# Causal attention with normalised probabilities, values as the stationary operand, two heads on the array's column halves

## The diff under test

The row sums are inverted one item at a time, and VectorE multiplies the probabilities in SBUF by them before TensorE turns them. The product with the values takes the values (128 keys x 64) as the stationary operand and the turned probabilities (128 queries) as the moving one, two heads into the two partition halves of one bank, so a tile's eight heads come out as columns. The four banks are split into `ohi` and `olo` inside the pipeline. `heads3` and its transposes are gone. Four bank uses fewer are planned, so that the rotation is shifted from there on; the bank of `ranks` in the experts' part is set to 7.

```diff
@@ -809,7 +809,7 @@
         attn_count = [0]
         heads_count = [0]
 
-        def attn_units(name, heads, keys, by_tile=False, lag=1, together=1, last_first=False, grouped=False):
+        def attn_units(name, heads, keys, by_tile=False, lag=1, together=1, last_first=False, grouped=False, columns=None):
 
             items = [(h + i, t, keys(t)) for h in range(0, heads, together) for t in range(NT) for i in range(together)]
             if by_tile:
@@ -819,7 +819,11 @@
             out = heads_count[0]
             attns[name] = dict(items=items, base=base, lag=lag, together=together, group=group, out=out)
             attn_count[0] += len(items)
-            heads_count[0] += len(items) // group
+            heads_count[0] += len(items) // (1 if columns else group)
+            if columns:
+                split = turn_count["split"]
+                turns[columns] = dict(tiles=len(items) // group, depth=KH, halves=1, normalise=False, **turn_count)
+                turn_count["split"] += len(items) // group
             for i in range(len(items) + 2 * lag):
                 n = base + i
                 if i < len(items) and i % together == 0:
@@ -828,10 +832,12 @@
                 if lag <= i < len(items) + lag:
                     banks.plan(f"{name}/t{i - lag}", (probs_turned, n - lag + 1))
                 j = i - 2 * lag
+                out_bank = f"{columns}/{j // group}.0" if columns else f"{name}/o{j // group}"
                 if j >= 0 and j % group == 0:
-                    banks.plan(f"{name}/o{j // group}", (heads_out, out + j // group + 1), hold=grouped)
+                    read = (cols_lo, split + j // group + 1) if columns else (heads_out, out + j // group + 1)
+                    banks.plan(out_bank, read, hold=grouped)
                 if j >= 0 and grouped and j % group == group - 1:
-                    banks.release(f"{name}/o{j // group}")
+                    banks.release(out_bank)
                 yield
 
         def two_of(t):
@@ -877,6 +883,62 @@
                                                start=b == 0, stop=b == keys // P - 1)
                     if j % group == group - 1:
                         banks.filled(ins, f"{name}/o{j // group}")
+                yield
+
+        def pe_attn_columns(pe, name, columns, factors, v, probs, probs_t):
+
+            items, base, lag, group, divided = (attns[name][n] for n in ("items", "base", "lag", "group", "out"))
+            for i in range(len(items) + 2 * lag):
+                if i < len(items) and i % attns[name]["together"] == 0:
+                    pe_scores(pe, name, i, factors)
+                j = i - 2 * lag
+                if j >= 0 and j % 2 == 1:
+                    _, t, keys = items[j]
+                    pe.wait_ge(probs_turned, base + j + 1)
+                    if j % group == 1:
+                        out = banks.open(pe, f"{columns}/{j // group}.0")
+                    at = j % group // 2 * P
+                    for b in range(keys // P):
+                        for m in (j - 1, j):
+                            ins = nc.tensor.matmul(out[half(m % 2), at:at + P], v(items[m][0], b), probs_t[m % (lag + 1)][:, b * P:(b + 1) * P],
+                                                   start=b == 0, stop=b == keys // P - 1, skip_group_check=True)
+                    if j % group == group - 1:
+                        banks.filled(ins, f"{columns}/{j // group}.0")
+                j = i - lag
+                if 0 <= j < len(items):
+                    _, t, keys = items[j]
+                    pe.wait_ge(heads_out, divided + j + 1)
+                    acc = banks.open(pe, f"{name}/t{j}")
+                    for b in range(0, keys, P):
+                        ins = nc.tensor.transpose(acc[:, b:b + P], probs[j % (lag + 1)][:, b:b + P], ident)
+                    banks.filled(ins, f"{name}/t{j}")
+                yield
+
+        def dve_attn_columns(dve, steps, name, scale, band, masked, peaks, sums, probs, split):
+
+            items, base, lag, group = (attns[name][n] for n in ("items", "base", "lag", "group"))
+            for i in range(len(items) + 2 * lag):
+                if 1 <= i <= len(items):
+                    dve.wait_ge(probs_made, base + i)
+                    inverted = steps.mark(nc.vector.reciprocal(peaks[:, 31 + i:32 + i], sums[:, i - 1:i]))
+                if i < len(items):
+                    _, t, keys = items[i]
+                    n = base + i
+                    acc = banks.take(dve, f"{name}/s{i}")
+                    if i >= 2:
+                        dve.wait_ge(probs_made, n - 1)
+                    off = (NT - 1 - t) * P
+                    nc.vector.scalar_tensor_tensor(out=masked[i % 2][:, 0:keys], in0=acc[:, 0:keys], scalar=scale,
+                                                   in1=band[:, off:off + keys], op0=ALU.mult, op1=ALU.add).then_inc(scores_in, 1)
+                    dve.wait_ge(scores_in, n + 1)
+                    nc.vector.tensor_reduce(peaks[:, i:i + 1], masked[i % 2][:, 0:keys], AX_X, ALU.max, negate=True).then_inc(peak_made, 1)
+                if 1 <= i <= len(items):
+                    steps.after(inverted)
+                    own = probs[(i - 1) % (lag + 1)][:, 0:items[i - 1][2]]
+                    nc.vector.tensor_scalar(own, own, peaks[:, 31 + i:32 + i], None, ALU.mult).then_inc(heads_out, 1)
+                j = i - 2 * lag
+                if j >= 0 and j % group == group - 1:
+                    next(split)
                 yield
 
         def dve_attn(dve, steps, name, scale, band, masked, peaks, sums, heads):
@@ -915,8 +977,8 @@
                                             ALU.mult).then_inc(heads_out, 1)
                 yield
 
-        def act_attn(act, name, masked, peaks, sums, probs, probs_t):
-            items, base, lag = (attns[name][n] for n in ("items", "base", "lag"))
+        def act_attn(act, name, masked, peaks, sums, probs, probs_t, split=None):
+            items, base, lag, group = (attns[name][n] for n in ("items", "base", "lag", "group"))
             for i in range(len(items) + 2 * lag):
                 if i < len(items):
                     h, t, keys = items[i]
@@ -932,6 +994,9 @@
                     if j >= lag + 1 and attns[name]["group"] == 1:
                         banks.take(act, f"{name}/o{j - lag - 1}")
                     nc.scalar.activation(probs_t[j % (lag + 1)][:, 0:keys], acc[:, 0:keys], ACT.Copy).then_inc(probs_turned, 1)
+                j = i - 2 * lag
+                if split and j >= 0 and j % group == group - 1:
+                    next(split)
                 yield
 
 
@@ -2246,7 +2311,6 @@
         sig_ga_first = sb("sig_ga_first", [P, 2, T], at=put.at[0] - 4096)
         sig_glu = put("sig_glu", [P, KH, T])
         conv_sq = sb("conv_sq", [P, KH, T], at=put.at[0] - 8192)
-        heads3 = sb("heads3", [P, NT, H], at=put.at[0] - 8192)
         uhi = put("u_hi", [P, KH, T], F32R)
         ulo = put("u_lo", [P, KH, T], F32R)
 
@@ -2332,8 +2396,8 @@
             for hf in range(2):
                 yield from wide_units(f"pw.{hf}.0", 4, lambda j, hf=hf: (merged_made, 4 * hf + j + 1))
 
-        in_turn(attn_units("fox", NHEAD, lambda t: (t + 1) * P, by_tile=True, lag=2, together=2, last_first=True, grouped=True), beside_fox_units())
-        plan_turn("foxo", NT, KH, normalise=False)
+        in_turn(attn_units("fox", NHEAD, lambda t: (t + 1) * P, by_tile=True, lag=2, together=2, last_first=True, grouped=True,
+                           columns="foxo"), beside_fox_units())
         for i, n in enumerate(GATE_A[2:4]):
             plan_wide(n, 2, lambda j, i=i: (ga_sig, 4 + 2 * i + j + 1))
         for hf in range(2):
@@ -2373,8 +2437,7 @@
             pe.wait_ge(fox_in, 12)
             pe.wait_ge(fox_lo, 8)
             pe.wait_ge(forget_dve, 8)
-            in_turn(pe_attn(pe, "fox", fox_factors, lambda h, b: fv[:, b, half(h)], probs3, probst3), pe_beside_fox(pe))
-            in_turn(pe_turn(pe, "foxo", lambda t: heads3[:, t, :], fox_heads_ready))
+            in_turn(pe_attn_columns(pe, "fox", "foxo", fox_factors, lambda h, b: fv[:, b, half(h)], probs3, probst3), pe_beside_fox(pe))
             for n in GATE_A[2:4]:
                 pe_wide(pe, n)
             columns_ready(pe, "foxo")
@@ -2396,9 +2459,6 @@
             pe.wait_ge(conv_lo, KH)
             for hf in range(2):
                 yield from pe_wide_steps(pe, f"pw.{hf}.0", acts=(uhi, ulo))
-
-        def fox_heads_ready(eng, t):
-            eng.wait_ge(heads_out, attns["fox"]["out"] + NT)
 
         def act_phase3(act):
             make_hi(act, act_slab, slab_no["glu_gate1"] + 1)
@@ -2447,11 +2507,10 @@
                     nc.scalar.activation(merged[:, 2 * i + j, :], acc[:, :], ACT.Sigmoid).then_inc(gate_sig, 1)
                 make_hi(act, act_slab, slab_no[n] + 1 + SPLIT)
             act.wait_ge(conv_lo, KH)
```

(13 more changed lines are left out.)

## The program it belongs to

```python
def fox_attention(q, k, v, logf):
    B, T, H, dh = q.shape                      # 1, 512, 8, 64
    nb = T // Q_BLOCK                          # Q_BLOCK = 128
    scale = dh ** -0.5
    c = jnp.cumsum(logf, axis=1).transpose(0, 2, 1)
    ...
    def block(args):
        q_i, c_i, i = args
        s = jnp.einsum("bhqd,bhkd->bhqk", q_i, kh).astype(jnp.float32) * scale
        s = s + c_i[..., :, None] - c[:, :, None, :]
        qpos = i * Q_BLOCK + jnp.arange(Q_BLOCK)
        s = jnp.where(kpos[None, :] <= qpos[:, None], s, -jnp.inf)
        p = jax.nn.softmax(s, axis=-1)
        return jnp.einsum("bhqk,bhkd->bhqd", p.astype(vh.dtype), vh)
    ...
# in second_block:
        attn = fox_attention(q..., k..., v..., logf)
        attn_out = attn @ attn_branch_w[l]
        merged = jax.nn.sigmoid(gate_c) * conv_out + jax.nn.sigmoid(gate_a) * attn_out
        x = x + merged @ w_out[l]
```

## The kernel as it stood

| what | value |
|---|---|
| median time (3 runs) | 1438.97 us |
| profiled execution, span | 1443.3 us |
| TensorE busy over the span | 1364.7 us (95%) |
| VectorE / ScalarE / GpSimd busy | 720.0 / 609.2 / 493.9 us |
| TensorE share of the chain that ended last | 85% |
| attention stretch (first scores to last turn) | 927.2 to 1016.6 us |
| VectorE: scale and mask, then maximum, one item of 384 keys | 0.55 us each |
| ScalarE: exponential of one item of 384 keys | 0.61 us |
| VectorE: product of 512 columns from PSUM (`merged`) | 0.69 us |

### One profiled run, no edit

How to read it: one execution, slowest core, us unless ns; L and a number is a source line. 1 busy time by engine, 2 the same in 40 slices (tenths; PEclk the granted TensorE clock), 3 DMA queues, 4 the chain that set the end, 5 groups by cost and what they waited for, 6 DMA issues and landing times.

```text
span 1443.3 us, 19574 instructions
## 1 busy us (share of the span) xinstructions
PE 1364.7 (95%) x7919; PEld 1094.5 (76%) x7919; DVE 720.0 (50%) x1073; ACT 609.2 (42%) x958; POOL 493.9 (34%) x196
## 2 busy tenths in 40 slices
PE   6999999998999999999989999999999996799996
PEld 5787877776788888888868887787888875577662
DVE  3276386654545515234061696534254165666655
ACT  4444354454533314223142234744334454365643
POOL 2441132002256636545415464521334510310102
PEclk9999999899999999999999999999999998899999
DMA  6221213201444332232233333211343516889955
GB/s 228 88 95 49 64 59 111 75 2 45 146 157 150 103 115 90 88 110 95 88 116 99 107 104 115 65 53 59 117 143 100 200 59 240 261 326 421 416 229 190
DMA packets 95524, 193.99 MB, mean 134 GB/s; under 512 B 6789, under 2 KB 56360, under 8 KB 88776
## 3 DMA queue, kind: packets, MB, share of 16 engines
q1 hardware_dynamic: 89096, 170.66, 34.7%
q0 software_dynamic: 3888, 13.13, 2.5%
q10 hardware_dynamic: 2448, 8.91, 1.5%
HBM read 171.17 MB, written 21.51 MB: 133 GB/s over the span
## 4 chain that ended last, share of the span: by engine, by line
PE 85%; DVE 5%; issue 3%; DMA 3%; ACT 2%; POOL 2%; SPq 0%; POOLq 0%; DVEq 0%; ACTq 0%
PE bank L530 23%; PE bank L512 13%; PE bank L514 13%; PE bank L513 13%; PE bank L3080 4%; PE bank L876 3%; PE bank L850 2%; PE bank L865 2%; PE bank L763 1%; PE bank L1293 1%; PE bank L3009 1%; PE bank L1270 1%; DMA expert_rows<-hn_rows_dram,listed_tokens 1%; POOL slot_tokens_dram L3510 1%; ACT whi L441 1%
## 5 line engine op out<-in xcount | busy, mean ns | idle before, releaser
L449 POOL TENSOR_TENSOR wlo<-raw,whi 128x2048 fp32r<-128x2048 f32 (+1 forms) x82 | 374.1, 4563 | 500.1 <-ACT whi L441 451.5
L441 ACT ACTIVATE whi<-raw 128x2048 fp32r<-128x2048 f32 (+1 forms) x84 | 159.1, 1895 | 254.4 <-PE bank L514 231.9
L2170 DVE TENSOR_TENSOR ffn_relu<-ffn_relu 128x512 f32<-128x512 f32 x32 | 97.6, 3051 | 102.2 <-ACT ffn_relu L2150 102.2
L530 PE MATMUL bank<-alo,whi 128*128 128x512 f32 x352 | 139.9, 398 | 1.5 <-DVE alo L786 1.5
L530 PE MATMUL bank<-ahi,whi 128*128 128x512 f32 x352 | 137.9, 392 | 0.0
L512 PE MATMUL bank<-alo,whi 128*128 128x512 f32 (+1 forms) x344 | 136.9, 398 | 0.0
L514 PE MATMUL bank<-ahi,wlo 128*128 128x512 f32 (+1 forms) x344 | 134.7, 392 | 0.3 <-issue 0.3
L513 PE MATMUL bank<-ahi,whi 128*128 128x512 f32 (+1 forms) x344 | 134.6, 391 | 0.0
L530 PE MATMUL bank<-ahi,wlo 128*128 128x512 f32 x352 | 87.8, 391 | 0.0
L530 PEld LDWEIGHTS bank<-alo,whi 128*128 128x128 f32 x352 | 66.7, 189 | 18.3 <-DVE alo L786 1.9
L530 PEld LDWEIGHTS bank<-ahi,whi 128*128 128x128 f32 x352 | 66.7, 189 | 14.1 <-issue 0.5
(11 more groups left out here) (556 smaller groups left out, 2921.6 us busy)
## 6 DMA issues: line engine op xcount, KB each, us to landing
raw<-in_w_in_dram SPq DMA_DIRECT2D x18, 1024.0 KB, 5.3
expert_gate_up<-in_expert_w_gate_dram SPq DMA_DIRECT2D x17, 1024.0 KB, 10.8
expert_gate_up<-in_expert_w_up_dram SPq DMA_DIRECT2D x17, 1024.0 KB, 13.4
expert_down<-in_expert_w_down_dram SPq DMA_DIRECT2D x17, 1024.0 KB, 7.2
raw<-in_w_ffn_up_dram SPq DMA_DIRECT2D x16, 1024.0 KB, 5.5
raw<-in_w_ffn_down_dram SPq DMA_DIRECT2D x16, 1024.0 KB, 5.1
raw<-in_w_in_first_dram SPq DMA_DIRECT2D x12, 1024.0 KB, 5.4
raw<-in_w_out_dram SPq DMA_DIRECT2D x8, 1024.0 KB, 5.2
```

The lines of the kernel that those rows point to most:

```text
L441: nc.scalar.activation(whi[:, n % SPLIT, 0:k * c], raw[:, n % RAW, 0:k * c], ACT.Copy).then_inc(hi_made, 1)
L449: nc.gpsimd.tensor_tensor(wlo[:, n % SPLIT, 0:k * c], raw[:, n % RAW, 0:k * c], whi[:, n % SPLIT, 0:k * c].bitcast(F32), ALU.subtract).the ...
L530: ins = nc.tensor.matmul(acc, of, by, start=first and i == 0, stop=last and i == products - 1)
L2170: nc.vector.tensor_tensor(relu2[:, n % 2, :], relu[:, n % 2, :], relu[:, n % 2, :], ALU.mult).then_inc(up_sq, 1)
```

## Expected

TensorE was taken to bound the attention: 7.4 us from the products plus 1.75 from the transposes less 4.8 for array shape gave about 4.3 us, less 1.5 for the loop. Forecast 1436 us, 8 in 10 between 1429 and 1443.

## Measured

The kernel now needs 0.69% more time.

The changed kernel takes 1453.8 us (median of 7 runs, 1445.2 to 1456.33) against 1439.47 us before (7 runs): the two medians lie 14.3 us apart. The runs of both kernels taken together give a ratio of 1.0069, 95% interval 1.0042 to 1.0096, so 6 to 14 us slower. The profiled execution of the changed kernel was the fastest of its seven (1445.2 us), and its span equals that of before.

The account below looks back on a forecast made before the run.

Parts of the forecast that it names:

- TensorE's work: In the attention: 7.4 us from cheaper products plus 1.75 from dropped transposes, less 4.8 for array shape, about 4.3 us gained.
- Products with the values at half the cost a record: On the attention's chain: from about 0.10 to 0.055 us a record, so 16.1 us become about 8.7, 7.4 less.
- the price of changing the array's shape: TensorE going from full shape and back: 0.3 us for each of the 16 new excursions, 4.8 us lost.
- the transposes at the end: Sixteen transposes at the attention's end, 1.75 us on the chain, were to vanish.
- The rate: Products on alternate column halves were to go at 0.055 us a record, as another stage already did.
- The loop through ScalarE and VectorE: Attention pipeline: 2.0 us loop at 384 keys against TensorE's 2.1 us a step; sometimes holds TensorE, 1.5 us taken off.
- The rival that was named: The loop sets the pace of 24 thin-filler steps, 0.4 us each, 9.6 us; kernel about 5 us slower, 1444; no chance given.
- Later stages: Behind the attention: bound by TensorE, they should pass the rest of the gain on; no size of their own.

## Afterwards

### Why the prediction was wrong

- The forecast was 1436 us, 3 us faster, within 1429 to 1443; measured were 1453.8 us, 0.7% slower. The main cause: GpSimd makes the remainder of each slab of weights after rounding, one instruction of about 4.56 us (a split). Four of the 32 new VectorE multiplications of the probabilities run into a split and are held until it ends (1.36, 4.84, 3.09 and 3.68 us instead of 0.28 to 0.48), TensorE waits for them before it turns the probabilities, and the attention, from its first scores to the first matmul of the gate projection behind it, takes 96.1 us instead of 89.2. With the splits cut into pieces of about 0.7 us the longest multiplication took 1.05 us, the attention 86.2 us, and the kernel came back to 1.001 of before (0.998 to 1.004).
- **TensorE's work: right in sign, too small.** Products with the values at half the cost a record, less the price of changing the array's shape, less the transposes at the end, were to give 4.3 us. With the division left out the attention was 6.1 us shorter than before. The rate was as read from another stage, 0.054 us a record (at the forecast's rates 16.1 us become 8.9 rather than 8.7, a slip of 0.2); products and the transposes behind them went from 27.3 to 24.5 us on the chain, where 27.3 - 7.4 + 4.8 had been 24.7, and the rest came from the transposes at the end (about 1.5 us) and from the matmuls of other projections between them (46.7 to 45.1 us). TensorEngine Tiling (Array Packing) of the Trainium skill, section Key Properties, says that changing the tiling mode drains the engine; the trace agrees, with 0.32 us from a full-shape matmul to the first product on column halves where 0.23 is the step.
- **The loop through ScalarE and VectorE: the step that failed.** TensorE now waits for an exponential, a mask, a maximum, an inversion and the multiplication. This was priced at 1.5 us, by adding durations of operations as they stand alone: 0.61 + 0.55 + 0.55 + 0.3 us at 384 keys against TensorE's 2.1 us. But the whole division cost 12.9 us (96.1 with it, 83.2 without), because the duration of the multiplication depends on what GpSimd does. With GpSimd's splits in pieces the division cost 3.0 us (86.15 against 83.16), twice the price, nearly all of it waits of TensorE (2.9 us, 2.2 of them at the first item). The other 10 us went with the long GpSimd instructions: 6.7 us of waits and 3.2 us of matmuls at a lower clock.
- **The sign that was missed stood in the profile of before.** There the row normalisation (128x1024, both inputs in SBUF) takes 1.28 us alone and 4.19 us where a GpSimd split runs, as the timelines of VectorE and GpSimd show:

```profile
1107.56 1.28 DVE L746 SCALAR_TENSOR_TENSOR normal<-x_res,sums,gain_row_b 128x1024 f32<-128x1024 f32 x1
...
1110.34 4.19 DVE L746 SCALAR_TENSOR_TENSOR normal<-x_res,sums,gain_row_b 128x1024 f32<-128x1024 f32 x1
...
1108.82 4.63 POOL L449 TENSOR_TENSOR wlo<-raw,whi 128x2048 fp32r<-128x2048 f32 x1 [6.27 <-ACT whi L441]
```

- The profile of before has a whole group of the kind, a product of 512 columns, SBUF by SBUF (least, median and greatest ns):

```profile
L2170 DVE TENSOR_TENSOR ffn_relu<-ffn_relu x32: 1391/3051/4712, 413.1 to 669.2; 128x512 f32<-128x512 f32 x32
```

- Those of 4.71 us meet a split of 4.60 us and those of 1.39 us a GpSimd instruction of 1.28 us, and end about 0.55 us behind it; a product with an input from PSUM takes 0.69 us. Before the change the attention had no VectorE operation of that kind on its way; its masks read PSUM and its maxima read one tile, and neither is held. In the changed kernel both run beside a split (973.35 to 977.91) at their usual length, and the multiplication behind them does not:

```profile
973.35 4.56 POOL L449 TENSOR_TENSOR wlo<-raw,whi 128x2048 fp32r<-128x2048 f32 x1 [20.31 <-ACT whi L441]
...
973.97 0.56 DVE L931 SCALAR_TENSOR_TENSOR masked<-bank,consts 128x384 f32<-128x384 f32 x1
...
974.56 0.55 DVE L934 TENSOR_REDUCE peaks<-masked 128x1 f32<-128x384 f32 x1
...
975.03 3.09 DVE L938 TENSOR_SCALAR probs<-probs,peaks 128x384 f32<-128x384 f32 x1
```

- SBUF — State Buffer of the Trainium skill, section Who interferes with whom, states this as a rule: a VectorE instruction in a two-port mode, which `tensor_scalar` can enter, or with two inputs in SBUF, against a GpSimd instruction that reads SBUF, shares a port with GpSimd, whichever comes second is blocked for the whole instruction, and `tensor_reduce` isn't concerned. The runs agree, with 4.84 us for the `tensor_scalar`, 5.10 us for a form with two SBUF inputs and 0.55 us for the reduction; which came first can't be read from the recorded starts, 948.48 us for the held multiplication and 948.50 for the split. That the port is what holds them is the skill's; the runs show the hold, which forms it takes, and that it lasts as long as one GpSimd instruction.
- **The rival that was named**, a loop that sets the pace and makes the kernel about 5 us slower, had the right direction and, for the attention's 6.9 us, nearly the size, but by luck: its mechanism was 0.4 us lost in each of 24 steps. In truth 28 of the 32 multiplications took their usual length, and four lost 11.3 us between them (12.97 us less 1.65 at their usual length).
- **Later stages** were to pass the difference on. They gave part of it back: from the attention's end to the end of the program the two profiles of before took 426.9 and 425.8 us, those of the changed kernel 421.7 and 422.4; why is open. Putting the later stages back on their old PSUM banks did not help (1.0106 of before). So from the attention's start on the changed kernel is only 1.7 and 3.3 us longer in the two pairs of profiles, and the rest of the measured 6 to 14 us is not assigned. The part ahead of the attention, the same code, took 925.4 us in one profile of the changed kernel and 937.8 in the other (granted clock between 100 and 200 us: 0.98 and 0.88). That the long splits cost the kernel its time is shown by the measured times (1.006 to 1.015 of before with them and the old banks, 0.998 to 1.004 with short ones), not by a profile: the one profile with short splits is of that variant's slowest run, and from the attention's start on it takes 517.0 us, against 517.8 and 518.4 in the changed kernel.

### What to carry to other kernels

Before a VectorE operation is put on a path that TensorE waits for, look at where its inputs lie and at what GpSimd does meanwhile: in the profile, compare the shortest and the longest of a group, and set the long ones against GpSimd's timeline. Where an operation from SBUF to SBUF of the kind held here can't be avoided, keep the GpSimd instructions beside it short (eight pieces instead of one took the longest multiplication from 4.84 to 1.05 us and cost GpSimd about a quarter more time), or leave the operation where it reads PSUM, as the masks do, which were not held. Scaling the small result once a tile, as the kernel did before, also kept the division out of the loop.

### What the runs showed of the hardware

A hold can cost TensorE more than its wait. After the multiplication of 4.84 us, for which TensorE had stood still for 2.80 us, its granted clock was 0.53 for the next 3.6 us, the lower of its levels for most of it, and matmuls of 512 columns followed each other by 0.43 us instead of 0.23. After a wait of 2.06 us it was 0.50 over 3 us. It didn't always fall: after the waits of 2.60 and 1.94 us of the same profile it stayed at 1.00, and in the variant whose later stages had their old PSUM banks back it stayed at 1.00 after a wait of 2.08 us too. So the length of the wait alone doesn't settle it; what does is open. With GpSimd's work in pieces the clock stayed at 1.00 over the whole attention.
